# A conditioned two-layer trunk on 8 cores: adaLN sums on TensorE in column quarters, layer 1's last 64 tokens in paired plain fp32

## The diff under test

- **adaLN.** All 48 units go to TensorE. A unit is 8 plain fp32 matmuls: 32 identical columns of c as stationary operand, 256 columns moving, each of four column quarters of the vector into its own 32 partitions of one PSUM bank (`ada_unit`, now in TensorE's order, ahead of the block's first matmul). After the vector's fourth unit ScalarE copies 128 x 256 out (`ada_rows`), and `ada_sum` unfolds it with a `quad` selector: 2 or 3 matmuls.
- **Order.** `ADA_BEFORE` is new: 8 units before G0; 11 from A0 to P1, 17 from U0 to OUT1, four together before (0, FG0), none elsewhere in layer 0's FFN; in layer 1 four before G0 (taken in the gap before its transposes) and one before each of A1, V1, P1, U1. (1, SC_F) and (1, GT_F) moved into layer 0.
- **Paired plain fp32.** Every slot of layer 1 after P1 is direct. Two successive rows of the contraction go to output partitions 0 to 63 and 64 to 127, with a stationary operand of 64 columns; the same half moves and sums follow (for FO the two column halves take the two places, so it needs one half move and no sum). The operands are whole fp32 tiles, so `plain_lo` and the low parts fall away there, for h2 and cv a copy as well. `h_own` and GpSimd's work go; `mask_mixing` runs on VectorE.
- **Layer 0.** Every other slot of U0, U1, T00, T01, T10, T11 is direct too, on the unrounded `h_whole` with 128 columns.
- **Ring.** `RAW` 9 to 10.
- **Convolution.** Layer 0 from A1 on (27 of 62 steps by P1), layer 1 from V0's second slot (17 by P1), the rest to T20's end.
- **Order around PB.** T20 goes before PB0; the mean comes inside PB0, the variance inside PB1; z's first transposes go inside G1. At the very end both halves of FO wait for the last slot.

```diff
-RAW = 9
+RAW = 10
...
+for _l, _vector, _blocks in (
+        (0, (0, GT_M), ("A0", "A0", "G1", "G1")), (0, (0, SH_F), ("A1", "A1", "V0", "V1")),
+        (0, (0, SC_F), ("P0", "P0", "P1", "U0")), (0, (1, SH_M), ("U1", "T00", "T01", "T10")),
+        (0, (1, SC_M), ("PA0", "PA1", "POOL", "T11")), (0, (1, SC_F), ("T20", "PB0", "PB1", "T21")),
+        (0, (1, GT_F), ("PC0", "PC1", "OUT0", "OUT1")), (0, (0, GT_F), ("FG0",) * 4), (1, (1, GT_M), ("G0",) * 4),
+        (1, (1, SH_F), ("A1", "V1", "P1", "U1"))):
+    for _q, _b in enumerate(_blocks):
+        ADA_BEFORE.setdefault((_l, _b), []).append((*_vector, _q))
...
-DIRECT = (0, 0, 3, 2, 6, 5)
+WHOLE_H = ("U0", "U1", "T00", "T01", "T10", "T11")
...
+def paired(l, b):
+    return l == DEPTH - 1 and b not in BOTH_TILES
...
-    n = DIRECT[stage(b)]
-    return l == DEPTH - 1 and b not in BOTH_TILES and b != "POOL" and n > 0 and s % n == 0
+    return paired(l, b) or (b in WHOLE_H and s % 2 == 0)
...
-CONV_FROM, CONV_TO = "V0", "PB0"
+CONV_UNTIL = "T20"
+CONV_EARLY = (27, 17)
...
+            def ada_rows(l, vec):
+                k = VECTORS.index((l, vec))
+                act.wait_ge(*ada_used.at(l, vec, VEC_UNITS - 1))
+                if k >= KEPT:
+                    pl, pv = VECTORS[k - KEPT]
+                    act.wait_ge(*ada_summed.at(pl, pv, 1 if pv in GT_ROW else 0))
+                nc.scalar.copy(blk(ada_part, k % KEPT, QUARTER), bank(ADA_BANK)[:, 0:QUARTER]).then_inc(*ada_kept.up(l, vec))
...
             def products(l, b, t, to, op, k, s, c, w, start, stop):
+                w_all = blk(raw_slot(s), c, w)
+                if paired(l, b):
+                    all_ = blk(op, k, P)[:, P - OWN:P] if op is h_whole else blk(op, k, OWN)
+                    side = c if b == "FO" else k % 2
+                    return pe.matmul(to[side * OWN:(side + 1) * OWN, :], all_, w_all, start=start, stop=stop)
                 if direct(s):
-                    return pe.matmul(to, blk(op, k, P).bitcast(f32), blk(raw_slot(s), c, w), start=start, stop=stop)
+                    return pe.matmul(to, blk(h_whole, k, P), w_all, start=start, stop=stop)
...
+            def ada_unit(l, vec, q):
+                k = VECTORS.index((l, vec))
+                if q == 0 and k:
+                    pe.wait_ge(*ada_kept.at(*VECTORS[k - 1]))
+                n = STREAM.index(("a", l, vec, q))
+                pe.wait_ge(*raw_arrived(n))
+                w = blk(raw, n % RAW, UNIT)
+                for kt in (2 * q, 2 * q + 1):
+                    for j in range(4):
+                        i = pe.matmul(bank(ADA_BANK)[32 * j:32 * j + 32, 0:QUARTER], c1(cact, kt).to_broadcast([P, 32]),
+                                      blk(w, 4 * (kt % 2) + j, QUARTER), start=kt == 0, stop=kt == CT - 1)
+                i.then_inc(*ada_used.up(l, vec, q))
...
             def gemm(l, b, operands, ready, bias=None, between={}, apart=False):
+                if b not in ADA_IN_GAP:
+                    ada_units(l, b)
...
                 w_in(l, "T11", (W,), between={2: po_turns})
-                gemm(l, "PB0", {W: po}, {W: halves(l, "po")})
...
-                gemm(l, "PB1", {W: po}, {W: halves(l, "po")}, between={2: variance})
                 w_in(l, "T20", (W,))
+                gemm(l, "PB0", {W: operand_of(l, "po")}, {W: halves(l, "po")}, between={1: average})
+                gemm(l, "PB1", {W: operand_of(l, "po")}, {W: halves(l, "po")}, between={0: variance})
```

More of the change, by code:

```diff
@@ L49 @@
 ROWS = 32
-BLOCKS = (["G0", "A0", "G1", "A1", "V0", "V1", "P0", "P1", "U0", "U1", "T00", "T01", "T10", "PA0", "PA1", "POOL", "T11",
-           "PB0", "PB1", "T20", "T21", "PC0", "PC1", "OUT0", "OUT1"]
+BLOCKS = (["G0", "A0", "G1", "A1", "V0", "V1", "P0", "P1", "U0", "U1", "T00", "T01", "T10", "PA0", "PA1", "POOL", "T11", "T20",
+           "PB0", "PB1", "T21", "PC0", "PC1", "OUT0", "OUT1"]
           + [f"{k}{i}" for i in range(SILU_PAIRS) for k in ("FG", "FU")] + ["FGU", "FO"])
@@ L152, in stacked @@
 def stacked(l, b, t):
-    return t == E or (l == DEPTH - 1 and b not in BOTH_TILES)
-STACKED = [k for k in INSTANCES if stacked(*k)]
+    return t == E or (paired(l, b) and b != "FO")
+LAST_FO = (DEPTH - 1, "FO", 0)
+STACKED = [k for k in INSTANCES if stacked(*k) or k == LAST_FO]
 HALF_KEPT = ("PA", "PB", "PC", "OUT", "FO", "FU", "FGU")
@@ L677, in _ @@
                 gate(1, 1)
-                passed_on("PB0")
+                gate(2, 0)
+                high_parts(FIRST[l, "PB0"] + ahead(l, "T20") + 2)
                 act.wait_ge(*centered.at(l))
@@ L711, in _ @@
                 root(l, "n2", W)
-                for j in range(2):
+                for j in range(0 if whole(l, "h2") else 2):
                     modulated_hi(l, "h2", W, j)
@@ L1084, in _ @@
                 after(l, "T11")
-                branch(1, 0)
-                after(l, "PB0")
+                feed_block(l, "T20")
+                function_input(l, "T20", W, blk(gates, 4))
+                after(l, "T20")
+                feed(FIRST[l, "PB0"] + ahead(l, "T20") + 2)
                 o, n = span(l)
@@ L1097, in _ @@
                 V.tensor_tensor(a3, a3, three(cstd[:, 0:n], 1).to_broadcast([P, CT, n]), ALU.mult).then_inc(*c_norm.up(l))
-                branch(1, 1)
-                after(l, "PB1")
-                for j in range(2):
+                branch(1, 0)
+                after(l, "PB0")
+                feed_block(l, "PB1")
+                for j in range(0 if whole(l, "cv") else 2):
                     dve.wait_ge(*c_is_hi.at(l, j))
@@ L1103, in _ @@
                                     ALU.subtract).then_inc(*c_is_lo.up(l, j))
-                feed_block(l, "T20")
-                function_input(l, "T20", W, blk(gates, 4))
-                after(l, "T20")
+                branch(1, 1)
+                after(l, "PB1")
                 feed_block(l, "T21")
```

353 lines of the change are left out of this document (189 added, 164 removed).

## What the kernel has to compute

```python
c_act = silu(c)
for l in range(2):
    sh_m, sc_m, gt_m, sh_f, sc_f, gt_f = split(c_act @ w_ada[l] + b_ada[l], 6)   # six vectors of 1024
    h = rmsnorm(x, g_mix[l]) * (1 + sc_m) + sh_m
    z = h @ w_in[l] + b_in[l]                       # 16 blocks of 512 columns
    u, v = gelu(z[U]), gelu(z[V]); p, a, a_gate = z[P], z[A], z[G]; gates = sigmoid(z[T0, T1, T2])
    y_a = (u * (tril(W_s) @ layernorm(v) + b_s)) @ w_pa[l]
    y_b = (multiscale_pool(p) through pool_w[l], * pool_scale) @ w_pb[l]
    y_c = silu(layernorm(depthwise_conv31(a * sigmoid(a_gate)))) @ w_pc[l]
    x = x + gt_m * ((gates0 * y_a + gates1 * y_b + gates2 * y_c) @ w_out[l])
    h = rmsnorm(x, g_ffn[l]) * (1 + sc_f) + sh_f
    x = x + gt_f * ((silu(h @ w_g) * (h @ w_u)) @ w_ffn_out[l])
return rmsnorm(x, g_final)
```

## The kernel as it stood

| | us |
|---|---|
| median of 3 runs | 828.7 (827.94 to 829.35) |
| the profiled execution, its own time | 827.26 |
| its span on the slowest core (5) | 825.5 |
| spans of the 8 cores | 810.9 to 825.5 |
| busy: PE / DVE / ACT / POOL | 640.3 / 708.6 / 408.2 / 13.4 |
| moved by DMA | 229.78 MB |

### Its profile

One profiled execution on the slowest core, in us unless ns is written; L12 is line 12 of the kernel. 1 busy time (PEld: TensorE's weight loads), 2 busy tenths in 40 slices (PEclk: granted clock), 3 DMA queues, 4 the chain that ended last, 5 costly groups with the idle time before them and its releaser, 6 DMA issues.

```text
span 825.5 us, 7549 instructions; the slowest of 8 cores (810.9 to 825.5 us)
## 1 busy us (share of the span) xinstructions
PE 640.3 (78%) x2488; PEld 478.1 (58%) x2488; DVE 708.6 (86%) x1175; ACT 408.2 (49%) x504; POOL 13.4 (2%) x9
## 2 busy tenths in 40 slices
PE   5868978757786297859979987875878579699884
PEld 5856756646564185648768765653445355365552
DVE  4579899999999979689868779999998868788876
ACT  2025435533542268335537747544256348377662
POOL 0002000000000000000000003000000000000000
PEclk9999989868999698768877897988898889989998
DMA  9999999865759389968999998999776559969991
GB/s 261 325 330 335 338 330 335 311 215 149 248 160 294 107 260 330 326 204 267 330 313 345 340 339 301 318 337 344 228 281 213 201 197 304 346 196 341 335 338 62
DMA packets 32246, 229.78 MB, mean 278 GB/s; under 512 B 3600, under 2 KB 3728, under 8 KB 4688
## 3 DMA queue, kind: packets, MB, share of 16 engines
q1 hardware_dynamic: 32208, 229.30, 84.0%
HBM read 229.03 MB, written 0.26 MB: 278 GB/s over the span
## 4 chain that ended last, share of the span: by engine, by line
DVE 51%; PE 24%; DMA 13%; issue 7%; ACT 4%; SPq 1%; DVEq 0%; ACTq 0%
DVE wlo L788 20%; DMA raw<-weights_in 13%; DVE conv L918 12%; PE psum L1207 5%; PE psum L1208 4%; PE psum L1209 4%; DVE ada_acc L772 4%; DVE ada_acc L773 3%; PE psum L1199 3%; PE psum L1203 2%; PE psum L1204 2%; ACT whi L528 2%; PE psum L1192 2%; DVE tmp_b L871 1%; PE psum L1278 1%
## 5 line engine op out<-in xcount | busy, mean ns | idle before, releaser
L528 ACT CAST whi<-raw 128x1024 fp32r<-128x1024 f32 x290 | 290.5, 1049 | 167.3 <-DMA raw<-weights_in 93.7
L788 DVE TENSOR_TENSOR wlo<-raw,whi 128x1024 fp32r<-128x1024 f32 x290 | 347.7, 1230 | 29.6 <-ACT whi L528 28.1
L1207 PE MATMUL psum<-whi,h 128*128 128x512 f32 x280 | 126.7, 453 | 50.3 <-DVE wlo L788 48.2
L1208 PE MATMUL psum<-whi,h 128*128 128x512 f32 x280 | 121.6, 434 | 0.0
L1209 PE MATMUL psum<-wlo,h 128*128 128x512 f32 x280 | 120.6, 431 | 0.0
L918 DVE SCALAR_TENSOR_TENSOR conv<-zc,col,conv 128x128 f32<-128x128 f32 (+1 forms) x480 | 118.3, 315 | 0.1
L1207 PEld LDWEIGHTS psum<-whi,h 128*128 128x128 f32 x280 | 60.4, 216 | 78.4 <-issue 39.1
L1209 PEld LDWEIGHTS psum<-wlo,h 128*128 128x128 f32 x280 | 60.4, 216 | 14.0
L1208 PEld LDWEIGHTS psum<-whi,h 128*128 128x128 f32 x280 | 60.8, 217 | 11.6
L773 DVE SCALAR_TENSOR_TENSOR ada_acc<-raw,cact,ada_acc 128x1024 f32<-128x1024 f32 x44 | 58.6, 1331 | 1.6
L772 DVE SCALAR_TENSOR_TENSOR ada_acc<-raw,cact,ada_acc 128x1024 f32<-128x1024 f32 x33 | 44.3, 1342 | 4.5 <-DMA raw<-weights_in 3.6
(11 more groups left out here) (227 smaller groups left out, 953.4 us busy)
## 6 DMA issues: line engine op xcount, KB each, us to landing
raw<-weights_in SPq DMA_DIRECT2D x212, 1024.0 KB, 12.1
ln_gb<-ln_rows_in SPq DMA_DIRECT2D x2, 1024.0 KB, 24.4
ws_t<-ws_in SPq DMA_DIRECT2D x1, 1024.0 KB, 28.9
fix<-fixed_in SPq DMA_DIRECT2D x1, 704.0 KB, 23.4
x_w<-x_in SPq DMA_DIRECT2D x1, 512.0 KB, 11.4
x_e<-x_in SPq DMA_DIRECT2D x1, 512.0 KB, 13.1
ws_t<-ws_in SPq DMA_DIRECT2D x1, 512.0 KB, 24.5
g_final<-final_in SPq DMA_DIRECT2D x1, 512.0 KB, 13.1
```

Source lines behind the costliest of these rows:

```text
L528: nc.scalar.copy(hi_slot(s), raw_slot(s)).then_inc(*hi_done.up(s))
L788: V.tensor_tensor(lo_slot(s), raw_slot(s), hi_slot(s).bitcast(f32), ALU.subtract).then_inc(*lo_done.up(s))
L1207: pe.matmul(to, hi, w_hi, start=start, stop=False)
L1208: pe.matmul(to, lo, w_hi, start=False, stop=False)
```

## Timing with the edit

New time over old: 0.862, so faster.

The changed kernel takes 714.7 us (median of four runs, 713.5 to 715.7) where the kernel before takes 829.0 on the same chip (827.9 to 830.5): a ratio of 0.862, 95% interval 0.860 to 0.864. The forecast was 717, faster. Chips differ by about 1% for the changed kernel alone: it took 708.7 us on another chip. It ran unaltered on these two only; on the two further chips of the experiments a kernel is compared with others of its chip that equal the unaltered one where both ran, or by its ratio to the kernel before, which leaves such differences 2 to 3 us wide.

What follows compares the result with a forecast made beforehand. Before: VectorE, TensorE and DMA alternate; after: DMA at 332 GB/s. Last landing 697 + ring 5 + tail 11.5 = 713.5 us span, 1.8 around it gives 715, about 717 as median; range 703 to 760.

Steps and rivals of the forecast that it cites:

- rival A: Whole kernel: DMA sets the end, 717 us, own range 705 to 730; chance 0.58.
- the last term: From span to median: 1.8 us around the span, and the profiled execution 1.4 under the median, giving about 717.
- Paired unit 1.7 us: Layer 1 after P1: four plain fp32 matmuls at 0.43 us each on TensorE, 1.7 us per unit.
- adaLN unit 1.7 us: TensorE: eight matmuls of 256 columns at 0.215 us, one after another; range kept 0.4 to 3.4 us.
- A direct slot in layer 0: TensorE: two plain matmuls replace six fp32r, saving 0.5 us per slot, 6 us for twelve.
- (c): Layer 0, U0 to PB1 with T20: VectorE 94 plus 7 of waits, TensorE 100, DMA 111; consumer about 106, 14 behind.
- The consumer's schedule: Stage-by-stage lag behind landings: 19 us at layer 0's P1, 14 at PB1, 23 to 25 at the gaps.
- the term: Ring of ten units, 31.5 us: lags of 19 to 25 us cost nothing, peaks 0 to 6; 5 us in all.
- B: Layer 0 stays behind as TensorE's adaLN work and VectorE's chain add: 16 to 22 us stall, about 742; chance 0.22.
- C: Layer 1's paired matmuls run singly at 1.2 GHz, 3.44 us per unit: 737 us; chance 0.09.
- D: Last half: chains PB, PC, OUT and norm keep holding the ring; 737, with B 762; chance 0.07.
- E: Plain fp32 matmul onto 64 partitions much dearer: 5.0 us per paired unit reaches 829, 1.7 a matmul 950; chance 0.04.

Runs made afterwards that it cites:

- experiment 5: Changed kernel with the 12 direct slots of layer 0 split again: 715.7 us, 7 to 9 more than kernels equal to the unaltered one on that chip.
- experiment 4: Changed kernel with RAW back from 10 to 9 buffers, nothing else: 715.3 us, 6 to 8 us more than kernels equal to the unaltered one on that chip.
- experiments 9 and 10: Changed kernel with adaLN units loaded by half: 686.7 us; changed kernel with eight adaLN units moved back to layer 1: 722.1 us against 708.7.
- experiment 3: Changed kernel with each adaLN unit's matmuls ordered quarter by quarter: 709.5 us against 708.7 unaltered.
- experiment 1: Changed kernel with all four matmuls of a paired unit on one column half, except POOL and FO: 707.4 us; repeated, 708.2 against 708.7 unaltered.

## Review

### Why the prediction was right, and where it was not

**The bound and the sum held.** DMA sets the end (rival A). Last landing 702.0 for 697 plus 5; tail 11.6 for 11.5; span 713.6 for 713.5; median 714.7 for 717. What is left is the last term: the profiled execution (715.3) lies 0.6 us over the median here, where it lay 1.4 under it before. The landings along the way: P1 131.8 for 131, OUT1 291.8 for 289, P1 of layer 1 489.5 for 484. VectorE 469.9 for 465. TensorE's wait of 16.6 us for `po` ahead of PB0 is gone, as T20 stands between. That the prices below could be wrong without harm is the other side of it: TensorE was not the bound, and its errors cancelled.

**The price of a plain fp32 matmul failed.** "A plain fp32 matmul of 512 columns starts every 0.43 us": that is a record, and a matmul is two, 0.86 us. The terms built on it:
- Paired unit 1.7 us: measured four rounds of 0.43, 1.72, and 1.94 from the first record to the end of the last. Two errors cancelled: half the price, and no overlap where two run together.
- adaLN unit 1.7 us "if the quarters run one after another, 0.43 if four run side by side": measured 1.07, 0.86 of distance. The right lower bound would have been 0.86 and the right serial value 3.4. The row that I chose by was a misread one, and the choice against overlap was wrong; some 0.8 us a unit too dear, 10 us over the twelve of U0 to PB1.
- A direct slot in layer 0 "saves 0.5": it costs TensorE 0.34, 10 us too cheap over the twelve. That these 10 us and the adaLN units' 10 stand in the same stage and cancel is luck. The gain, 7 to 9 us for twelve (experiment 5), comes from VectorE, which the prediction had counted under (c).

**The consumer's schedule.** P1's last buffer was free 21.9 us after landing for 19, PB1's 16 for 14: right within 3 us. The FFN of layer 0 was not: the lag should have fallen to 11 us by its end, and FO's last buffer was free after 22.8. Three sizes were too small there. OUT1's last buffer came free 17.1 us after landing where 12 were forecast; from then to the first FFN matmul, 308.9 to 322.5, are 13.6 us for a gap of 11; and the FFN's 396 matmuls end at 436.1, 113.6 us later, for 110. Of these last 3.6 us, 2.1 lie behind the gap, where 13 matmuls start 0.43 us apart, the distance of 1.2 GHz, and not 0.263. Peaks of 23 to 25 us were forecast at the gaps. Behind the second gap A0 of layer 1 has 24.6, but the first peak came at T00 and the first SC_M unit, where VectorE is full, and the highest at FO's ninth unit (26.1). In all, the ring lost 5 us by last landing (702.0 for 697), the size of the term; by the dents in GB/s it is 7.6 us, and experiment 4 shows how near the edge this is, 7 us for one buffer. The term's cover rested on a reload of some 6 us in an empty queue: in the two large dents one takes 7.4 (issued 182.7, landed 190.1; 433.1 and 440.5), so that the ten buffers cover 24 us.

**Readings of the rows.** The holes in the earlier trace rows are slices 9 to 12, 14, 18, 29, 31 to 33 and 36; slices 13 (294) and 34 (304) are not under 250. No sum rests on it. In the earlier trace rows the granted clock of 0.83 from 162 to 303 us is not the lowest of a long stage: 0.79 stands from 366 to 490, where TensorE is busy 117 of 124. It is lower, 0.58, only in the gap at 355.

**The rivals.** B (TensorE and VectorE add in layer 0, 742) did not happen, but its place was one of the right ones: experiments 9 and 10 show that layer 0 has a few us in hand, and one wrong placement of eight units costs 13. C (paired matmuls at 1.2 GHz): the granted clock was 0.97 in the last stage here; on the third chip it was 0.79 between 600 and 650 us, a paired unit took 2.33 us there, and the time was no longer:

```profile
630.82 2.33 PE L1238 MATMUL psum<-raw,h_all 128*64 128x512 f32 x8 [0.76 <-DMA raw<-weights_in]
```

(that timeline is of the kernel of experiment 3, whose paired part is unaltered). Its rounds start 0.53 us apart throughout. Such a reading is no sign of gaps: the FFN of layer 0, where TensorE is busy 106.8 of 114 us, has 0.79 too (312 to 426 us). The rule of HAM oscillation in the Trainium skill (TensorE: Matmul & The Clock Gate) shows in this stage only behind its longest pauses: behind the norm near 600 us and near 650, where another transfer stands between the units, a few rounds on most cores start 0.86 us apart, the distance of 1.2 GHz. The pauses of about 1 us between paired units hardly ever brought it. The unit would have to pass 3.16 us to matter. D (chains keep holding the ring in the last stage): the lag falls to 2.1 us by PC0, so no. E, slower: its doubt was justified, as such a matmul alone does cost 0.86 us, twice what I had read from the nearest row; but 5.0 us per unit was the point of balance, and even one half after the other it was 2.9 (experiment 1).

**What the parts are worth.** Splits of layer 1 67 to 70 us, adaLN off VectorE 55 to 58, the tenth buffer 7, direct slots of layer 0 7 to 9, placement of the eight units 13. They don't add up to the 114 us of the change and need not: each was taken away alone from a kernel in which the others had made DMA the bound.

### What to carry over

Count records against the instructions that the code issues before dividing a group's time: a plain fp32 matmul is two records, and the ratio to fp32r (0.86 to 0.23 us for 512 columns) is the number to plan with. Once transfers are the bound, order them so that light units (here adaLN's) lie among those that cost the vector engine most; the same units elsewhere cost 13 us. And test a reserve by halving the bytes, and read the result by stage: it shows which engine comes next in each, and how far behind. A ring of buffers also fills where TensorE alone is the slower one, as at FO's end in layer 0; the order in which the last slots are released counts there.

### What the hardware showed

- Plain fp32: two records per matmul, each 0.43 us apart for 512 columns, against one of 0.23 for fp32r: 3.7 times. The Trainium skill (FP8 and Floating Point Precision, TensorE Precision Notes) counts four passes for true fp32; this case agrees within a tenth.
- Column halves run two at a time (8 records in 1.94 us), quarters four at a time (16 in 1.07), also when the program lists two of one quarter in a row (16 in 1.09).
- At the start of the kernel adaLN's records stand at the distance of 1.2 GHz (fours 0.43 us apart, 16 in 1.93) while the granted clock reads 1.00.
- Halving the columns of a quarter's matmul halves its distance (0.22 to 0.12 us) at twice the number of weight loads.
- With all eight cores loading, core 2 holds 333 to 337 GB/s in the stages in which nothing holds the transfers up (48 to 197 us long), and on the eight cores of that execution the units from U0 of layer 1 on land 3.13 to 3.18 us apart on average.
- The same kernel takes 714.7 us on one chip and 708.7 on another while the kernel before differs by 0.3%: the last units land at 694.8 to 702.0 us on the one and at 688.7 to 694.5 on the other, in kernels that are the same. From 20 to 130 us the cores of the one load at 332 to 335 GB/s, those of the other at 336 to 339. I take it that a kernel bound by DMA shows a chip's transfer rate, and one bound by VectorE doesn't; this was not tried by itself.
